# Where a chunk's ScalarE operations and the sample state's scaling stand in a hybrid encoder trunk

**Trace summary.** One profiled execution on the slowest core, in us unless ns is written; L12 is line 12 of the kernel. 1 busy time (PEld: TensorE's weight loads), 2 busy tenths in 40 slices (PEclk: granted clock), 3 DMA queues, 4 the chain that ended last, 5 costly groups with the idle time before them and its releaser, 6 DMA issues.

```text
span 1395.5 us, 25616 instructions; the slowest of 8 cores (1377.2 to 1395.5 us)
## 1 busy us (share of the span) xinstructions
PE 1272.8 (91%) x7496; PEld 694.2 (50%) x7496; DVE 844.7 (61%) x2036; ACT 586.0 (42%) x1037; POOL 258.0 (18%) x439
## 2 busy tenths in 40 slices
PE   5568999998899999999999999999999988899887
PEld 4324555554454555555455545555555545555543
DVE  3657565555665567656765677566755665555645
ACT  1344333355624344434543454345434555433421
POOL 0011122121112122112121222122111201111111
PEclk9977787899999999999999999999999999999999
DMA  8977528565525454455554555455445505346543
GB/s 270 333 262 245 191 91 280 178 203 195 190 104 192 154 173 162 145 161 186 181 159 151 189 159 167 151 176 187 148 153 169 180 29 169 79 145 187 113 119 113
DMA packets 68394, 238.69 MB, mean 171 GB/s; under 512 B 7743, under 2 KB 9279, under 8 KB 63013
## 3 DMA queue, kind: packets, MB, share of 16 engines
q1 hardware_dynamic: 67685, 234.96, 51.8%
q0 software_dynamic: 576, 2.10, 0.8%
HBM read 200.44 MB, written 38.69 MB: 171 GB/s over the span
## 4 chain that ended last, share of the span: by engine, by line
PE 76%; DVE 9%; issue 5%; DMA 4%; ACT 4%; POOL 1%; SPq 1%; DVEq 0%; ACTq 0%; POOLq 0%
PE ps_f L704 43%; PE ps_f L779 16%; PE ps_f L700 6%; DMA sb_wout<-wblk 3%; PE ps_st L736 2%; PE ps_o L752 2%; DVE sb_W L1105 1%; PE ps_f L682 1%; PE ps_t L767 1%; PE ps_t L629 1%; PE ps_a L719 1%; PE ps_a L721 1%; DVE sb_Call L1176 1%; PE ps_o L748 1%; DMA sb_gate_bc<-w_out 1%
## 5 line engine op out<-in xcount | busy, mean ns | idle before, releaser
L704 PE MATMUL ps_f<-sb_hT,sb_ring 128*128 128x512 bf16 (+1 forms) x3456 | 759.5, 373 | 38.5 <-ACT sb_hT L871 8.2
L704 PEld LDWEIGHTS ps_f<-sb_hT,sb_ring 128*128 128x128 bf16 x3456 | 326.3, 101 | 382.5 <-issue 112.2
L1276 POOL TENSOR_TENSOR sb_stt<-sb_stt,sb_mhalf 128x1 f32<-128x1 f32 x132 | 85.4, 647 | 870.6 <-DVE sb_stt L1192 861.9
L779 PE MATMUL ps_f<-sb_wout,sb_ycat 128*128 128x512 bf16 x1024 | 232.9, 381 | 2.2 <-DVE sb_ycat L1210 1.4
L779 PEld LDWEIGHTS ps_f<-sb_wout,sb_ycat 128*128 128x128 bf16 x1024 | 99.7, 98 | 119.7 <-issue 8.4
L700 PE MATMUL ps_f<-sb_ring,sb_hT 128*128 128x256 bf16 x1056 | 132.7, 283 | 7.5 <-ACT sb_ring L839 3.9
L906 ACT ACTIVATE sb_hn<-ps_o,sb_stt 128x256 bf16<-128x256 f32 x132 | 74.5, 564 | 141.5 <-POOL sb_stt L1278 118.8
L900 ACT ACTIVATE sb_Cbf<-sb_Call,sb_dLbc 128x514 bf16<-128x514 f32 x120 | 86.3, 719 | 100.4 <-DVE sb_Call L1176 91.2
L1225 DVE TENSOR_TENSOR sb_tmp<-ps_f,sb_gate_bc 128x512 f32<-128x512 f32 x64 | 44.2, 691 | 127.8 <-PE ps_t L767 84.8
L700 PEld LDWEIGHTS ps_f<-sb_ring,sb_hT 128*128 128x128 bf16 x1056 | 106.5, 101 | 29.2 <-issue 8.8
L830 ACT ACTIVATE sb_hT<-sb_xreg,sb_modT,sb_Amod 128x512 bf16<-128x512 f32 (+1 forms) x80 | 49.4, 650 | 109.8 <-DVE sb_xreg L1004 109.8
(11 more groups left out here) (159 smaller groups left out, 1454.1 us busy)
## 6 DMA issues: line engine op xcount, KB each, us to landing
sb_ring<-scr SPq DMA_DIRECT2D x168, 512.0 KB, 4.9
sb_wout<-wblk SPq DMA_DIRECT2D x41, 1024.0 KB, 10.9
sb_xb<-x SPq DMA_DIRECT2D x61, 512.0 KB, 5.2
y<-sb_xb SPq DMA_DIRECT2D x33, 512.0 KB, 5.7
scr<-sb_ring SPq DMA_DIRECT2D x28, 512.0 KB, 10.0
sb_xreg<-xT SPq DMA_DIRECT2D x48, 256.0 KB, 4.0
sb_xreg<-st_Cn SPq DMA_DIRECT2D x4, 1028.0 KB, 8.9
Cn_o<-sb_xreg SPq DMA_DIRECT2D x4, 1028.0 KB, 10.0
```

The source lines that it names most:

```text
L704: i = pe.matmul(bk[:, 0:N], lhsT=w[:, kc * 256 + f * 128:kc * 256 + (f + 1) * 128], rhs=hv(h)[:, kc, 0:N], start=(kc == 0), stop=(kc == 7))
L779: i = pe.matmul(bk[:, 0:512], lhsT=yv(h)[:, ec, tt * 128:(tt + 1) * 128], rhs=wout[:, ec, nh * 512:(nh + 1) * 512], start=(ec == 0), stop= ...
L1276: g.tensor_tensor(out=q[:, 12:13], in0=q[:, 9:10], in1=mhalf[:, 0:1], op=ALU.pow).then_inc(S["pool_done"], tick("pool_done", "hr", n))
```

**Timings so far.**

| | us |
|---|---|
| median of 3 runs | 1386.61 |
| lowest, highest | 1386.56, 1559.25 |
| the profiled execution, its own time | 1397.08 |
| its span (slowest core, first to last instruction) | 1395.5 |
| spans of the eight cores | 1377.2 to 1395.5 |

**Computes.**

```python
h = rmsnorm(x, g_norm) * (1 + scale) + shift
u = einsum('btd,de->bte', h, w_in)            # 1024 -> 7 * 1024 + 8
xp, zp, q, k, v, o, zm, ig, fg = split(u)
y_pool = pool_mixer(xp, buf, ...) * silu(zp)   # trailing windows 2/4/8/16, then w_pool
# mLSTM, 4 heads of 256, chunk by chunk:
S   = (q @ k.T) * D
num = S @ v + decay0 * (q @ C0)
h   = num / max(|nq|, exp(-m))
C   = dL * C0 + (wL * k).T @ v
hm  = head_layernorm(h) * g_head
y_m = hm * sigmoid(o) * silu(zm)
x   = x + gate * (concat(y_pool, y_m) @ w_out)
y   = rmsnorm(x, g_final)
```

**Change tried.**

`put` now adds up the weights of the fillers that it writes, and sets a list of `between` behind a filler only once 8 have come together since the last one. A filler of weight 8 or 16 behaves as before. And `CbfS` stands at the head of group 2 instead of group 3.

```diff
     def put(self, group, s, g, between):
         for kind, a in self.extra(s, g):
             self.units.append((kind, a))
+        since = 0
         for w, us in group:
             self.units.extend(us)
-            if w and between:
+            since += w
+            if since >= 8 and between:
                 self.units.extend(between.pop(0))
+                since = 0
...
-        if s >= 28 and g == 3:
+        if s >= 28 and g == 2:
             out += [("CbfS", dict(s=s + 1))]
```

**Effect.** Run time went down by 1.1%.

| | before | changed |
|---|---|---|
| median, us | 1386.61 | 1372.0 |
| ratio, 95% interval | | 0.9887 (0.9857 to 0.9916) |
| the same in a second series (nine and five executions) | 1386.4 | 1372.56, 0.9902 (0.9888 to 0.9916) |
| the profiled execution, its span | 1395.5 | 1370.4 |

A forecast was written before the change was run, and what follows sets the result against it. PE was taken to bound the kernel, busy 1272.8 of 1395.5 us; 9.6 us of waits plus 4.3 of 8.7 us of clock make 13.9 us, taking the median from 1386.6 to 1372.7 us, range 1365 to 1383, its own 1369 to 1377.

The forecast's parts named there:

- Waits at the small places: Chunks 116, 121, 126: PE waits 1.7 us for v's drain in place of 2.7 for k's; 3.0 us won.
- Waits at the folds and for the casts at chunk 129: PE's waits for drains at chunks 5 and 21 and for CbfS go: 2.9, 1.0 and 2.7 us.
- The clock: Stretches at 1.2 GHz behind PE's waits at small places, folds and chunk 129: up to 8.7 us, half taken, 4.3.
- the 4.8 us of that term: Slow stretches behind the waits at chunks 116, 121, 126: 1.6 us each, up to 4.8 us at three places.
- the row of 1.64 us: A PE wait for DVE until 1201.48, behind which the clock stayed at 1.00; evidence that 1.7 us might keep it.
- Rival 1: Waits shrink but slow stretches stay or move to the next pause: 1377.0 us; chance 0.20.
- the sum: Whole kernel: 9.6 us of waits plus 4.3 of clock, 13.9 us in all, for a median of 1372.7 us.
- Rival 4: Slower than before: casts wait for their load, PE pays beyond 13.5 us; 1392.2 us at 20 us each; chance 0.05.
- Rival 3: What the fold of step 1 gives is taken back in step 3 by staged weights: 1376.7 us; chance 0.10.
- Rival 2: All slow clock stretches go along with the waits, 18.3 us in all: 1368.3 us; chance 0.08.

The follow-up runs named there:

- e3: The changed kernel, but with the casts at the head of group 2 in phase 34 alone, at group 3 in phases 28, 30 and 32: ratio 0.9917.
- e5: The changed kernel, but at the three small-product places ACT's held-back list stands behind v's drain too: ratio 0.9919.
- e11: The changed kernel with later pooling-row products, ACT's list behind v's drain and casts ahead in phase 34 alone: 1365.7 us, ratio 0.9846.

**Why the forecast came out, step by step.**

The time came within 1 us. The mechanism was right where it says which waits go; two terms were off in opposite directions, and their errors nearly cancel.

- **Waits at the small places.** Forecast 3.0 us, measured 8.2 - 4.9 = 3.3. v's drain is late next, with 1.65 us, as said.
- **Waits at the folds and for the casts at chunk 129.** Forecast 2.9, 1.0 and 2.7; measured 3.9 for the first two together and 2.7. They went whole.
- **The clock: the term that was mis-sized.** Taken at 4.3 of 8.7 us. In the profiles 9.6 and 6.7 us went, but against four cores before; over all executions it is 33.3 - 27.7 = 5.6. The prediction's reason for the half, that another core need not have as many slow stretches as core 7, was sound: at the small places core 7 had one at all three, the eight cores together at 15 of 24, so the 4.8 us of that term were 3.2 in the mean. What it left open is whether they go, and they went whole: behind 1.65 us no stretch came in 168 of 168, as the row of 1.64 us had said. Rival 1 falls. The Trainium skill's "TensorE: Matmul & The Clock Gate", section "A second HAM failure mode: psum-queue depth-cycling", tells of an engine that pauses briefly between groups of products often enough to swing between its two clocks; the trace agrees with it behind 2.3 us (11 of 24) and not behind 1.65.
- **What was missing from the sum.** The drain behind the casts, 0.8 to 1.7 us in the mean of the cores after 1150 us, and the rows' weights, 1.5 to 1.6: 2.4 to 3.2 us together. The casts' move in phases 28, 30 and 32 was costed at nothing. Rival 4 had its mechanism and its point (13.5 us; measured 13.5 and 14.3) but was bounded with the landings of one core. The loads on GpSimd stood in no step: they are issued behind a norm whose place in the order does not move, so what PE wins between the norm and them shortens their lead.
- **The sum.** In the profiles 9.9 us of waits went at the places named and 2.4 to 3.2 came; with smaller changes elsewhere (`hn` waits 1.1 to 1.4 us less) all waits fell by 9.3 and 9.1 us (82.3 to 73.0 and 73.2), where 9.6 were forecast. Over all executions the 14.4 us are 5.6 of clock and 8.8 of the rest, against 4.3 and 9.6. The median, which is that of the slowest core, shows 13.8 to 14.6.
- **Rival 3** (step 3 takes back step 1) did not come: 5.2 us of waits for staged weights against 5.4. **Rival 2** (all stretches go) was right that none stays at the small places, but its 18.3 us hold core 7's stretches, and it lacks the new waits.

**What to carry to other kernels.**

When an order is loosened, look at every transfer that stands behind the place, on all cores, and ask what ties its issue: a core that gains 3 us upstream can meet it 3 us sooner. Edits that bring nothing one by one (e3, e5) can bring something in another version (4.9 us in e11), so they need not be thrown away at once. Count a slow clock stretch together with the pause ahead of it: shortening three pauses from 2.7 to 1.65 us was worth about as much in clock (3.4 us) as in waiting (3.3). And compare cores of like clock, over many executions; the median of the slowest core hid the folds' 6.3 us, and four cores of one profile made 17.5 us out of 14.4.

**What the runs showed of the hardware.**

- The clock behind a pause of TensorE at the same three places, in versions that differ in ACT's order or in what follows: down in 39 of 72 after 2.7 us, in 11 of 24 after 2.3, in 0 of 168 after 1.65.
- A load of 1028 KB behind six or seven of 512 KB took 11.6 to 16.6 us from issue to landing, and 8 to 12 us when it was issued later, at a DMA share of 0.98 to 1.01 in between: on the core looked at, about half of the delay of the issue was won back by the landing.
- With two loads issued by GpSimd 2 to 3 us earlier, another queue's load took 15.9 to 18.2 us in place of 6.9 to 9.2, and PE waited 1.9 to 4.1 us on every core for what stood behind it on ScalarE, where it had waited at most 0.3.
